# Forward substitution of the 16x16 blocks: VectorE in fixed turns, or GpSimd between its transfers

**Profiler page.** How to read it: one execution, slowest core, us unless ns; L and a number is a source line. 1 busy time by engine, 2 the same in 40 slices (tenths; PEclk the granted TensorE clock), 3 DMA queues, 4 the chain that set the end, 5 groups by cost and what they waited for, 6 DMA issues and landing times.

```text
span 2013.8 us, 44653 instructions
## 1 busy us (share of the span) xinstructions
PE 1883.0 (94%) x18996; PEld 1715.0 (85%) x18996; DVE 1252.9 (62%) x2189; ACT 937.4 (47%) x1840; POOL 76.7 (4%) x155
## 2 busy tenths in 40 slices
PE   5999989989999898889999999999899999889998
PEld 4899978878888787778989999788799788679997
DVE  3555356776446775778556654577654586769953
ACT  3334455544456534423444444645444674353343
POOL 0000000110000100000000000001200011000000
PEclk8999999989999988999999999999999898889999
DMA  7877755556465565699775666554553545369873
GB/s 258 234 224 222 210 168 168 164 152 170 127 177 149 153 158 129 192 279 277 204 210 148 181 178 183 161 157 136 138 138 101 138 117 140 100 156 265 249 199 108
DMA packets 556516, 353.32 MB, mean 175 GB/s; under 512 B 19620, under 2 KB 515270, under 8 KB 555022
## 3 DMA queue, kind: packets, MB, share of 16 engines
q1 hardware_dynamic: 490634, 302.74, 53.4%
q10 hardware_dynamic: 60756, 38.81, 7.5%
q0 software_dynamic: 4928, 8.92, 1.7%
HBM read 332.27 MB, written 18.50 MB: 174 GB/s over the span
## 4 chain that ended last, share of the span: by engine, by line
PE 74%; DVE 10%; DMA 7%; ACT 4%; issue 3%; POOL 1%; ACTq 1%; SPq 0%; DVEq 0%; POOLq 0%
PE bank L903 71%; DMA ring<-in_ffn_up 3%; PE bank L652 2%; DMA ring<-in_w_ada 2%; DVE ring_r L725 2%; DVE far L1976 1%; ACT w_hi_r L717 1%; DMA far<-t_blocks 1%; POOL far L628 1%; DVE big L1976 1%; DVE y L1976 1%; DVE big L609 1%; DVE big L608 1%; DVE big L1979 1%; ACT far L617 0%
## 5 line engine op out<-in xcount | busy, mean ns | idle before, releaser
L903 PE MATMUL bank<-big_r,w_hi_r 128*128 128x264 f32 x4160 | 1075.1, 293 | 48.0 <-DVE h_r L1979 24.2
L903 PE MATMUL bank<-big_r,ring_r 128*128 128x264 f32 (+1 forms) x3456 | 991.3, 287 | 0.0
L903 PEld LDWEIGHTS bank<-big_r,w_hi_r 128*128 128x128 f32 x4160 | 745.6, 191 | 109.7 <-issue 89.0
L903 PE MATMUL bank<-h_r,w_hi_r 128*128 128x264 f32 x2752 | 794.1, 289 | 0.0
L725 DVE TENSOR_TENSOR ring_r<-ring,w_hi_r 128x1024 fp32r<-128x1024 f32 (+2 forms) x440 | 523.4, 1195 | 390.6 <-ACT w_hi_r L717 386.8
L717 ACT CAST w_hi_r<-ring 128x1024 fp32r<-128x1024 f32 (+2 forms) x440 | 452.1, 1028 | 450.6 <-PE bank L903 201.6
L903 PEld LDWEIGHTS bank<-big_r,ring_r 128*128 128x128 f32 (+1 forms) x3456 | 659.7, 191 | 1.0
L903 PEld LDWEIGHTS bank<-h_r,w_hi_r 128*128 128x128 f32 x2752 | 527.5, 192 | 1.6 <-issue 0.5
L903 PE MATMUL bank<-ring,c 128*32 128x256 f32 x1152 | 94.1, 407 | 17.9 <-DMA ring<-in_w_ada 14.8
L903 PE MATMUL bank<-big,far 64*64 64x64 f32 (+2 forms) x1440 | 104.3, 256 | 0.0
L903 PEld LDWEIGHTS bank<-big,far 64*64 64x64 f32 (+1 forms) x1440 | 87.5, 140 | 9.6 <-issue 9.1
(11 more groups left out here) (300 smaller groups left out, 1873.3 us busy)
## 6 DMA issues: line engine op xcount, KB each, us to landing
ring<-in_ffn_up SPq DMA_DIRECT2D x176, 512.0 KB, 4.9
ring<-in_w_in SPq DMA_DIRECT2D x148, 512.0 KB, 3.9
ring<-in_w_ada SPq DMA_DIRECT2D x144, 512.0 KB, 4.4
ring<-in_ffn_down SPq DMA_DIRECT2D x64, 512.0 KB, 4.3
far<-in_state_gdn_ssm ACTq DMA_DIRECT2D x28, 512.0 KB, 6.2
ring<-in_ffn_down SPq DMA_DIRECT2D x32, 384.0 KB, 3.5
ring<-in_w_out SPq DMA_DIRECT2D x16, 512.0 KB, 4.9
out_sample_gdn_ssm<-far ACTq DMA_DIRECT2D x16, 512.0 KB, 5.0
```

The costliest lines, as they stand in the source:

```text
L903: return pe.matmul(out, lhsT, rhs, start=start, stop=stop)
```

**Old kernel.**

| what | value |
|---|---|
| time, median of 3 | 2011.35 us (2003.56 to 2017.03) |
| profiled execution: its time, its span | 2015.53 us, 2013.8 us |
| PE busy | 1883.0 us (94%) |
| DVE busy | 1252.9 us (62%) |
| ACT busy | 937.4 us (47%) |
| POOL busy | 76.7 us (4%) |
| chain that ended last | PE 74%, DVE 10%, DMA 7%, ACT 4%, issue 3%, POOL 1% |
| mean granted TensorE clock | 0.964 of full speed |

**Task.**

```python
L = jnp.where(strict, jnp.einsum('nbhcd,nbhsd->nbhcs', k_beta, kb) * decay, 0.0)
eye = jnp.eye(C, dtype=L.dtype)                      # C = 64
tinv = lax.linalg.triangular_solve(eye + L, jnp.broadcast_to(eye, L.shape),
                                   left_side=True, lower=True, unit_diagonal=True)
u = jnp.einsum('nbhcs,nbhse->nbhce', tinv, v_beta)
w = jnp.einsum('nbhcs,nbhsd->nbhcd', tinv, k_beta * jnp.exp(gc)[..., None])
```

**Change tried.** The substitution becomes a function of GpSimd, called between `fetch` and `store`; the table of turns and the calls of VectorE go.

```diff
--- before.py
+++ after.py
@@ -64,7 +64,6 @@
 Y_BANKS = (4, 1)
 B16 = 16
 CLEAR0, INV0 = (29, 35, 67), (32, 38, 72)
-SOLVE = ({21: (1, 4), 23: (4, 7), 24: (7, 10), 26: (10, 12), 27: (12, 15)}, {32: (1, 7), 33: (7, 15)}, {68: (1, 7), 69: (7, 15)})
 
 
 class Signal:
@@ -586,29 +585,27 @@
                 pool.wait_ge(block_out.sem, block_out.at(9 * run))
             pool.dma_start(t_blocks[:, :, :, :], solve_bufs[run][1]).then_inc(block_out.sem, block_out.one())
 
-        def solve(dve, run, first, end):
+        def solve(pool, run):
 
             got, both, prod = solve_bufs[run]
             got, t_m = square(got), both[:, :, :, 0]
 
             def after(i):
-                i.then_inc(dve_chain.sem, dve_chain.one())
-                dve.wait_ge(dve_chain.sem, dve_chain.all())
-
-            if first == 1:
-                if run == 1:
-                    dve.wait_ge(block_out.sem, block_out.at(9))
-                dve.wait_ge(block_in.sem, block_in.at(9 * (run + 1)))
-                after(dve.tensor_scalar(t_m, got.rearrange("p s t -> p t s"), -1.0, None, ALU.mult))
-                dve.memset(both.rearrange("p t s w -> p (t s w)")[:, 0:2 * NPR:2 * B16 + 2], 1.0)
-            for s in range(first, min(end, B16 - 1)):
+                i.then_inc(pool_chain.sem, pool_chain.one())
+                pool.wait_ge(pool_chain.sem, pool_chain.all())
+
+            if run == 1:
+                pool.wait_ge(block_out.sem, block_out.at(9))
+            pool.wait_ge(block_in.sem, block_in.at(9 * (run + 1)))
+            after(pool.tensor_scalar(t_m, got.rearrange("p s t -> p t s"), -1.0, None, ALU.mult))
+            pool.memset(both.rearrange("p t s w -> p (t s w)")[:, 0:2 * NPR:2 * B16 + 2], 1.0)
+            for s in range(1, B16 - 1):
                 rest = B16 - 1 - s
                 t_s, below = t_m[:, s + 1:B16, s:s + 1], t_m[:, s + 1:B16, 0:s]
                 p = prod[:, 0:rest * s].rearrange("p (a b) -> p a b", a=rest)
-                after(dve.tensor_tensor(p, t_s.to_broadcast([P, rest, s]), t_m[:, s:s + 1, 0:s].to_broadcast([P, rest, s]), ALU.mult))
-                after(dve.tensor_tensor(below, below, p, ALU.add))
-            if end == B16 - 1:
-                dve.tensor_copy(both[:, :, :, 1], t_m.rearrange("p t s -> p s t")).then_inc(solved.sem, solved.one())
+                after(pool.tensor_tensor(p, t_s.to_broadcast([P, rest, s]), t_m[:, s:s + 1, 0:s].to_broadcast([P, rest, s]), ALU.mult))
+                after(pool.tensor_tensor(below, below, p, ALU.add))
+            pool.tensor_copy(both[:, :, :, 1], t_m.rearrange("p t s -> p s t")).then_inc(solved.sem, solved.one())
 
         def clear(act, run):
 
@@ -890,6 +887,7 @@
                                 load_read(q)
                         gather(pool, run)
                         fetch(pool, run)
+                        solve(pool, run)
                         store(pool, run)
                         scatter(pool, run)
                     pool.wait_ge(lin_done.sem, done((l, *TILES[PROJ - 1])))
@@ -2367,16 +2365,12 @@
                             dve.memset(qk[:, :, 0:3], 0.0).then_inc(pads.sem, pads.one())
                             dve.tensor_copy(swa[:, :, :], qk[:, 0:2 * NT, NPR + 3:T + 3]).then_inc(swa_ready.sem, swa_ready.one())
                         for run in range(3):
-                            if run and t in SOLVE[run]:
-                                solve(dve, run, *SOLVE[run][t])
                             if 0 <= t - INV0[run] < 4:
                                 invert_dve(dve, run, t - INV0[run])
                         if 0 <= t - SEQ0 < 3 * NC and (t - SEQ0) % 3 == 2:
                             rwkv_seq((t - SEQ0) // 3)
                         for j in range(NT):
                             prep(j, t - PREP0 - 3 * j)
-                        if t in SOLVE[0]:
-                            solve(dve, 0, *SOLVE[0][t])
                         if 0 <= t - CONV0 < Q_TILES:
                             conv(t - CONV0)
                         if t == CONV0 + Q_TILES - 1:
```

**After the run.** The kernel now needs 0.68% more time.

| what | before | after |
|---|---|---|
| time, median of 20 | 2008.14 us (1995.08 to 2017.72) | 2020.49 us (2014.04 to 2029.44) |
| ratio after to before, 95% interval | | 1.0068 (1.0051 to 1.0085) |
| profiled execution: its time, its span | 2015.53 us, 2013.8 us | 2023.65 us, 2021.9 us |
| PE busy | 1883.0 us | 1889.0 us |
| DVE busy | 1252.9 us | 1219.8 us |

The change makes the kernel 0.7% slower. In the pair of profiled executions the difference is 8.1 us; 6.0 us of it is TensorE's busy time, for the same matmuls, and 2.1 us its idle time. The 8.1 us, and 3.3 us more, are lost from the third solve of the second layer on.

A forecast was written before the change was run, and what follows sets the result against it. It took TensorE to set the pace where the change acts. From 2011.35 us it took 5 us for VectorE's relief and added 3 us for the third solves: about 2010 us, range 1998 to 2035.

The forecast's parts named there:

- The first two solves of each layer have slack: First scatter waits for ScalarE's clearing until long after the solve; the second has about 5.5 us of slack after its store lands.
- A step costs GpSimd 0.3 to 0.45 us with its wait: 28 dependent steps per solve on GpSimd: 9 to 13 us, plus about 1.3 us for two copies, some 12 us.
- The third solve comes out at the same time: Third solve, without slack: 12 us on GpSimd against 11.7 us before; 0 to 3 us lost in two layers.
- VectorE's relief: Six solves off VectorE, some 45 us, mostly beside busy TensorE; gives back 1 to 2 us per late solve, about 5 us.
- The clock: TensorE's granted clock falls after it stands 18 us per layer; claimed only in the slow case of about 2045 us.
- The strongest way to the slower side: GpSimd step 0.8 us, solve 24 us; third 12 us late, second 6; about 2045 us; slower by over 1%: 0.18.

**Why the prediction missed the direction.**

The main cause of the slowdown: the third of the three solves of each layer, moved to GpSimd, makes TensorE stand 7.3 us in the first layer and 9.2 us in the second at the first product of the inverse, where it stood 1.6 us and not at all. With only that solve on GpSimd the kernel is 0.66% slower than before (2023.67 us, interval 0.43 to 0.89%); with that solve alone back on VectorE it is as fast as before (2010.44 us, 0.9996, 0.9977 to 1.0016). With the substitution steps left out TensorE waits for no blocks there. The prediction was 2010 us, no change; measured were 2020.49 us against 2008.14 us.

- *The first two solves of each layer have slack, so it does no harm that they run on GpSimd.* Right. The first scatter still waits for ScalarE's clearing, and the second is issued no later than before (464.34 us for 465.88 in the first layer); the kernel with only these two on GpSimd takes 2010.44 us against 2010.11 us. They also brought nothing that the interval of some 4 us shows, for about 7.5 us less work for VectorE per solve.
- *A step costs GpSimd 0.3 to 0.45 us with its wait, a solve 12 us, about the 11.7 us that it took on VectorE.* Here the sum failed first. A step took 0.40 us and 0.08 us of gap, 0.48 us in all, the two copies 1.8 us for the 1.3 that were counted, and the solve 14.6 to 15.7 us; the third took 15.7 and 15.3 us where VectorE had taken 11.4 us with some 4 us of its other work in between. Left out was the price beside a working VectorE: steps that run while VectorE subtracts the weights' high parts (1.23 us each) take 0.84 us in the mean, all others 0.30 us, some 2.7 us per solve. Of the Trainium skill the page "VectorE: DVE Perf Modes", section "Two Vector instructions with no wait between them", says that VectorE reads through an interface shared with GpSimd when it has a second tensor input in SBUF, or when a single input runs in one of the modes with two ports. That fits the subtraction. It fits the one-input instruction that replaced it for a test, which still held steps up to 0.76 us, if that ran in such a mode; its 0.69 us for the same 1024 elements suggest so, and no run shows it.
- *The third solve comes out at the same time, 0 to 3 us lost in two layers.* This failed. In the first layer GpSimd began the solve 2.0 us sooner than VectorE had, as VectorE was busy with other work when the blocks came, and still stored 2.3 us later. In the second it began no sooner, 4.2 us after the fetch for 4.1, and the store went 19.7 us after the fetch where it went 15.8 us after it, 3.9 us more. In the first layer the store also landed 2.0 us later; that wait was 4.49 us here, 3.95 us with only the third solve on GpSimd, and 2.33 us with 14 more steps in it, and what makes it long stays open.
- *VectorE's relief gives back 1 to 2 us per late solve, about 5 us in all.* This is the step that failed worst, and not by its size: the gain was added to the sum in full. The relief is real: from 660 to 690 us TensorE is busy 30.00 us instead of 26.81. But it comes earlier to a point that doesn't come earlier itself. In the first layer TensorE was free for the third inverse at 691.06 us for 695.00 and the blocks came at 698.39 for 696.56; in the second it was free 11.5 us sooner (3.2 us of it were gained before the fetch) and waited 9.2 us of that away. Over the execution TensorE's waits for VectorE in the three groups where they fell most came to 14.7 us less, and its waits for the scattered blocks to 17.2 us more. A gain ahead of such a point may not be added to the sum; it must be set against that point's slack. With the substitution steps left out, so that each solve is about 13 us shorter and nothing is inverted, the same relief shows: 1995.02 us, 0.95% faster than before.
- *The clock was in the prediction only on the slow side, for a solve of 24 us.* It belonged in the likely case. The first 64 matmuls of the third inverse took 3.65 us at a granted clock of 0.50 behind each of the two waits of the changed kernel, and 2.1 us at 0.97 and 1.00 in the kernel before. Over the changed kernel, the kernel before and six variants of them it was 3.65 us at 0.50 in all eight third inverses that stood behind a wait of 5.8 to 15.2 us, and 2.1 us at 0.97 to 1.00 in all seven behind a wait of 1.6 us or none. So such a wait is followed by the lower of the clock's two levels, 1.2 GHz for 2.4, and that costs 1.6 us in these matmuls alone. The Trainium skill's page "TensorE: Matmul & The Clock Gate", section "What's actually happening", has the clock throttled unless TensorE's activity releases it, with which these rows agree. Over all runs the mean clock was 0.965 to 0.968 in the four kernels of these eight whose longest such wait is 3.7 us or less, and 0.956 to 0.960 in the four where it is 7.3 us or more. How much of the loss the clock carries further on, and why, stays open. 6.0 of the 8.1 us between the profiled executions are TensorE's busy time, and behind the second layer's wait the granted clock was 0.79 for 29 us and 0.85 for 38 us, where it had been 0.94 and 0.95. But in the same two stretches it was 0.87 and 0.93 with only the third solve on GpSimd, with a wait of 7.4 us, and 0.88 and 0.92 with the third solve back on VectorE, without a wait. So the wait does not by itself account for the low 0.79 and 0.85 of this one execution.
- *The strongest way to the slower side: 0.8 us per step, a solve of 24 us, about 2045 us.* Its mechanism, TensorE standing at the third inverse, was the true one, and it needed no solve of 24 us. Fourteen steps more in each third solve, which then took 22.5 and 21.7 us, made the waits 13.3 and 15.2 us and the kernel 2033.48 us.

**What to carry to other kernels.**

Work taken off a busy engine ahead of a point where another chain must arrive is worth no more than the lead that this chain has there; ask which of the two ends last, and move the chain's own work only if it gets shorter. Where the moved work has ample slack (here the first two solves) the move is free and worth nothing, so it is right only if the relieved engine sets the pace. And price small dependent steps on GpSimd beside what VectorE does in the same microseconds, not alone. To a wait of TensorE as long as these (5.8 us and more) add what follows it at the lower clock, here 1.6 us in the next 64 matmuls alone; whether many short waits of the same sum are cheaper was not isolated.

**What the runs showed of the hardware that was not expected.**

- Of the 30 GpSimd steps that overlapped VectorE's 1024-element subtraction 18 took over 0.6 us, up to 1.39 us for 0.30 us of work, and ended just behind it; with a one-input instruction of 0.69 us in its place the longest step was 0.76 us. VectorE's own instruction isn't always untouched: of the 18 subtractions that overlapped a step seven took 1.29 to 1.33 us, all in the first two solves, and the other eleven 1.21 to 1.24 us; in the kernel before none took over 1.26 us.
- Alone, the GpSimd steps took 0.21 us for 14 elements and 0.29 to 0.31 us for 56, so about 2 ns per element; the transposing negation of 256 elements took 1.1 us where the transposing copy took 0.65 us, and on VectorE both took 0.39 us. The Trainium skill's page "GPSIMD Engine Reference", section "3.1 Elementwise — side-by-side cycle accounting", has about 2.6 cycles per element for two inputs; an estimate from it, at the 1.2 GHz that the page reckons with, is 2.2 ns, which agrees.
